# GpSimd makes eleven of the sample's low weight halves, and VectorE's places take prompt rows

## The edit

Low halves 24, 27, 29, 31, 33, 37, 39, 41, 43, 45 and 47 of the sample are made by GpSimd, with a semaphore of their own. Ahead of each, GpSimd first issues gathers for six rows beyond those that VectorE has taken where it would have made the half; then it waits for the high half. In the lists of counts VectorE takes more rows: nine in place of eight at five points of the mixer's outputs, four in place of three or two at eight points of the cross inputs, and (7, 8, 7, 5) in place of (7, 7, 7, 3) at the last four. An unused semaphore goes.

```diff
+    ASIDE = (24, 27, 29, 31, 33, 37, 39, 41, 43, 45, 47)
...
+    def is_aside(self, h):
+        return h >= 2 * W_END and h - 2 * W_END in self.ASIDE
+
+    def wait_low(self, eng, h):
+
+        if self.is_aside(h):
+            eng.wait_ge(self.aside_done, sum(self.is_aside(x) for x in range(h + 1)))
+        else:
+            eng.wait_ge(self.lo_done, self.made(h))
...
-    def split_lo(self, dve, h):
+    def split_aside(self, pool, bg):
+
+        for h, rows in self.rows_by.items():
+            bg.pool(pool, min(rows + bg.K - 3, bg.end))
+            pool.wait_ge(self.hi_done, h + 1)
+            pool.tensor_tensor(self.lo[:, h % 2], self.raw[:, h % 2], self.hi[:, h % 2].bitcast(F32),
+                               ALU.subtract).then_inc(self.aside_done, 1)
+        self.rows_by = {}
+
+    def split_lo(self, dve, h, bg=None):
         if h >= self.n or self.is_loaded(h):
+            return
+        if self.is_aside(h):
+            self.rows_by[h] = bg.done
             return
...
-                    bg.dve(dve, 4 if (j, c) == (2, 1) else 8)
-                    st.split_lo(dve, h + 2)
+                    bg.dve(dve, 4 if (j, c) == (2, 1) else 9)
+                    st.split_lo(dve, h + 2, bg)
...
+            st.split_aside(pool, bg)
             bg.pool(pool)
...
             for h in range(2, 10):
-                bg.dve(dve, 3 if h % 2 == 0 else 2)
-                st.split_lo(dve, H + h)
+                bg.dve(dve, 3 if h % 2 == 0 or q.first else 4)
+                st.split_lo(dve, H + h, bg)
...
             for h in range(10, 14):
-                bg.dve(dve, 7 if h < 13 else 3)
-                st.split_lo(dve, H + h)
+                bg.dve(dve, (7, 8, 7, 5)[h - 10])
+                st.split_lo(dve, H + h, bg)
```

More of the change, by code:

```diff
@@ L169, in __init__ @@
         self.loaded = [m.kept(f"w_loaded{i}") for i in range(2)]
-        self.hi_done, self.lo_done = m.kept("w_hi_done"), m.kept("w_lo_done")
+        self.hi_done, self.lo_done, self.aside_done = m.kept("w_hi_done"), m.kept("w_lo_done"), m.kept("w_lo_aside_done")
+        self.rows_by = {}
         self.lo_stored, self.lo_loaded = ([m.kept(f"w_lo_{x}{i}") for i in range(2)] for x in ("stored", "loaded"))
@@ L180, in made @@
     def made(self, h):
-        return sum(not self.is_loaded(x) for x in range(h + 1))
+        return sum(not self.is_loaded(x) and not self.is_aside(x) for x in range(h + 1))
+    def is_aside(self, h):
[5 more added lines that the diff above has]
+            eng.wait_ge(self.lo_done, self.made(h))
     def of_slot(self, h, kind):
@@ L194, in rest @@
             return
-        sp.wait_ge(self.lo_done, self.made(h))
+        self.wait_low(sp, h)
         if self.is_stored(h):
@@ L230, in wait @@
         else:
-            pe.wait_ge(self.lo_done, self.made(h))
+            self.wait_low(pe, h)
 class Outputs:
@@ L1146, in mixer_outputs @@
         o, o2, o3 = (Outputs(nc, ctx, x) for x in ("attn_o", "sg_o", "mix_o"))
-        sg_ready, sg_done, tmp_done = m.sem("sg_ready"), m.sem("sg_done"), m.sem("sg_tmp")
+        sg_ready, sg_done = m.sem("sg_ready"), m.sem("sg_done")
         NO = 2 * NT
@@ L1241, in each @@
                             bg.dve(dve, 1)
-                    st.split_lo(dve, h + 3)
+                    st.split_lo(dve, h + 3, bg)
                     if j == 0 and c == 0:
@@ L1875, in _ @@
                 bg.dve(dve, ROWS_XO)
-                st.split_lo(dve, H0 + 2 * c + 2)
+                st.split_lo(dve, H0 + 2 * c + 2, bg)
                 for t in range(NT):
@@ L1885, in _ @@
                 if c == 0:
-                    st.split_lo(dve, H0 + 3)
+                    st.split_lo(dve, H0 + 3, bg)
             norm.step(dve, NT - 1, G)
@@ L1889, in _ @@
             turn.dve(dve)
-            st.split_lo(dve, H0 + 5)
+            st.split_lo(dve, H0 + 5, bg)
             dve.wait_ge(small_in, 64)
```

## The program it belongs to

```python
def encoder_layer(x, mem, ...):
    h = rmsnorm(x, norm_mix_g)
    q, k, v, z_sg, gate_logits = jnp.split(h @ w_in, IN_SPLITS, axis=-1)
    ...
    attn_branch = block_attention(q, k, v) @ w_attn_o
    sg_branch = spatial_gating(jax.nn.gelu(z_sg), sg_norm_g, sg_w, sg_b) @ w_sg_o
    x = x + (g_attn * attn_branch + g_sg * sg_branch) @ w_out
    x = x + cross_attention(rmsnorm(x, norm_xa_g), rmsnorm(mem, norm_mem_g), wq_xa, wkv_xa, wo_xa)
    x = x + peer_ffn(rmsnorm(x, norm_ffn_g), w_peer_q, peer_k1, peer_k2, expert_down, expert_up)
    return x

def peer_ffn(...):      # one block of tokens
    q1, q2 = jnp.split((xb @ w_q).reshape(n, PEER_HEADS, PEER_D_KEY), 2, axis=-1)
    ...                 # scores against the keys, top 16 of each, top 16 of the pairs
    act = jax.nn.gelu(jnp.einsum('nhkd,nd->nhk', e_down[idx], xb))
    return jnp.einsum('nhk,nhkd->nd', g * act, e_up[idx])
```

## Where the time went without the edit

| | us |
|---|---|
| median of 3 runs | 2630.54 |
| lowest, highest | 2628.7, 2637.44 |
| the profiled execution: its time | 2631.61 |
| its span | 2629.8 |

### One profiled run, no edit

How to read it: one execution, slowest core, us unless ns; L and a number is a source line. 1 busy time by engine, 2 the same in 40 slices (tenths; PEclk the granted TensorE clock), 3 DMA queues, 4 the chain that set the end, 5 groups by cost and what they waited for, 6 DMA issues and landing times.

```text
span 2629.8 us, 38758 instructions
## 1 busy us (share of the span) xinstructions
PE 2457.1 (93%) x13131; PEld 2079.6 (79%) x13131; DVE 2203.7 (84%) x3953; ACT 1097.8 (42%) x1938; POOL 1360.0 (52%) x1054
## 2 busy tenths in 40 slices
PE   7989999899999999999986878999999999999997
PEld 5767888788876788878865667888988898988886
DVE  6355445886779897877899988999999999999999
ACT  4463444333257323333316993333333333343333
POOL 0000000315732555645754447888878877778885
PEclk9999999999999999999998999999999999999999
DMA  6735545457963897977942459999999999999997
GB/s 246 274 127 178 193 142 190 161 202 271 389 239 113 307 333 266 352 253 265 383 123 106 193 224 391 410 405 415 415 415 411 415 414 415 415 415 396 415 414 286
DMA packets 240278, 787.50 MB, mean 299 GB/s; under 512 B 21888, under 2 KB 75184, under 8 KB 219408
## 3 DMA queue, kind: packets, MB, share of 16 engines
q0 software_dynamic: 112288, 408.77, 39.8%
q1 hardware_dynamic: 127856, 377.00, 38.4%
HBM read 728.01 MB, written 57.67 MB: 299 GB/s over the span
## 4 chain that ended last, share of the span: by engine, by line
PE 38%; DVE 28%; issue 17%; DMA 8%; ACT 6%; POOL 3%; DVEq 0%; POOLq 0%; SPq 0%; ACTq 0%
PE lin L245 10%; PE lin L247 10%; PE lin L246 10%; DVE Y L2360 3%; DVE row_ring L138 2%; DMA rows<-in_up,now 2%; DVE w_lo L222 2%; DMA w_raw<-in_wall 2%; DVE rows L2347 2%; DVE w_raw L2347 2%; DMA G<-in_downT 2%; DVE low L2333 2%; DVE low L2338 2%; ACT row_ring L1811 1%; ACT w_hi L214 1%
## 5 line engine op out<-in xcount | busy, mean ns | idle before, releaser
L150 POOL DMA_INDIRECT row_ring<-in_down,IDX x256 | 359.4, 1404 | 316.5 <-DVE dots L138 243.3
L222 DVE TENSOR_TENSOR w_lo<-w_raw,w_hi 128x2048 fp32r<-128x2048 f32 x100 | 230.1, 2301 | 234.9 <-ACT w_hi L214 225.0
L245 PE MATMUL lin<-w_hi,T_hi 128*128 128x512 f32 x976 | 389.1, 399 | 15.9 <-DVE w_lo L222 7.9
L247 PE MATMUL lin<-w_hi,T_lo 128*128 128x512 f32 x976 | 388.6, 398 | 0.0
L246 PE MATMUL lin<-w_lo,T_hi 128*128 128x512 f32 x976 | 386.4, 396 | 0.0
L214 ACT ACTIVATE w_hi<-w_raw 128x2048 fp32r<-128x2048 f32 x116 | 221.9, 1914 | 364.3 <-PE lin L247 342.1
L2237 POOL DMA_INDIRECT rows<-in_up,now x192 | 311.3, 1621 | 66.0 <-issue 54.9
L245 PE MATMUL lin<-w_hi,c_hi 128*128 128x512 f32 x768 | 307.6, 401 | 20.9 <-DVE c_lo L2373 20.9
L138 DVE CUSTOM_DVE_ANT_0 row_ring<-row_ring,H 128x1024 f32<-128x1024 f32 x256 | 306.8, 1237 | 24.0 <-DMA row_ring<-in_down,IDX 23.2
L2237 POOL DMA_INDIRECT w_raw<-in_up,now x192 | 281.9, 1468 | 85.2 <-issue 43.0
L245 PE MATMUL tr<-T_hi,w_hi 128*128 128x384 f32 x896 | 304.4, 340 | 3.1 <-DVE low L2333 3.1
(11 more groups left out here) (296 smaller groups left out, 5263.9 us busy)
## 6 DMA issues: line engine op xcount, KB each, us to landing
w_raw<-in_wall SPq DMA_DIRECT2D x116, 1024.0 KB
row_ring<-in_up SPq DMA_DIRECT2D x128, 512.0 KB
G<-in_downT SPq DMA_DIRECT2D x112, 512.0 KB
wd<-dense_gates SPq DMA_DIRECT2D x32, 768.0 KB
weight_rests<-w_lo SPq DMA_DIRECT2D x16, 1024.0 KB, 5.1
w_lo<-weight_rests SPq DMA_DIRECT2D x16, 1024.0 KB, 4.9
dense_gates<-peer SPq DMA_DIRECT2D x6, 2048.0 KB, 7.2
dense_gates<-w_raw SPq DMA_DIRECT2D x6, 2048.0 KB, 6.3
```

Source lines behind the costliest of these rows:

```text
L150: pool.indirect_dma_start(self.ring[:, r % self.K, :], None, self.table, bass.IndirectOffsetOnAxis(ap=self.IDX[:, r:r + 1], axis=0)).then_ ...
L222: dve.tensor_tensor(self.lo[:, h % 2], self.raw[:, h % 2], self.hi[:, h % 2].bitcast(F32), ALU.subtract).then_inc(self.lo_done, 1)
L245: pe.matmul(out, lhs[0], rhs[0], start=start, stop=False, skip_group_check=True)
L247: return pe.matmul(out, lhs[1], rhs[0], start=False, stop=stop, skip_group_check=True)
```

## Measured

The edit cost 1.3% of the run time.

The kernel after takes 2665.05 us (median of 4 runs, 2662.73 to 2667.31) against 2631.69 us beside it (the median of four runs of the kernel before, the three of the table and one more): a ratio of 1.0133, with a 95% interval of 1.0118 to 1.0149. It is slower by 33 us.

What follows compares the result with a forecast made beforehand. The prediction took the last matmul of the peer query to bound routing's gain at 5.3 us, and raw load, high half and low half in series to set the cross inputs; +9 less 5.3 gave about +4: 2634 us, 2624 to 2645.

Steps and rivals of the forecast that it cites:

- a gain of 5.3 us in routing: Routing: the sums of T_hi and T_lo move from 1340.0 to about 1334.7 us, at most 5.3 us, however many rows go.
- a cost of 9 us upstream: Upstream of routing: slower halves, longer weight loads and rows ahead of TensorE's work, less two savings, sum to +9 us.
- the loop of raw load, high half, low half: Cross inputs, odd slot: GpSimd's slower subtraction (2.0 us) and a begun gather (0.7) delay halves 37, 39 and 41: +8 us.
- 2.2 us gained where VectorE no longer makes half 43: Cross inputs: VectorE no longer makes half 43 ahead of the transposes: -2.2 us.
- 2 us for gathers: Weight loads: twelve more gathers of 0.5 MB lengthen them: +2 us.
- 2.3 us for rows ahead of TensorE's work: Mixer's outputs: two of the added rows stand ahead of work that TensorE waits for: +2.3 us.
- -1: Ahead of cross attention: one low half less for VectorE to make: -1 us.

## Review

### Why the prediction was wrong: the price was GpSimd's time and VectorE's standstill, not a later low half

The prediction was no measurable change, +4 us, from a gain of 5.3 us in routing less a cost of 9 us upstream; measured was +33 us. The main cause is that GpSimd's time was taken from the gathers of rows that VectorE waits for, which cost 21 us; the second is that VectorE and GpSimd hold each other up where both read SBUF, which cost about 14 us more. The prediction had a term for neither.

**The gain was sized rightly.** It was argued that, however many rows leave the routing stage, the sums of T_hi and T_lo wait there for the last matmul of the peer query, so that only TensorE's own wait of 3.16 us and the 2.1 us between matmul and sums can be had. From the start of half 57 to the sums the kernel took 30.96 us before and 25.50 us after: 5.5 us. The rest of the time taken off VectorE became a wait of 20.88 us. With the eleven halves made by nobody and the rows moved, the kernel took 2628.59 us against 2630.24, a ratio whose interval contains 1: even a subtraction that costs nothing would not have made this change pay.

**The direction upstream was right, its size wrong by a factor of five.** From the start of half 24 (mixer's outputs) to that of half 57 (end of the peer query) the kernel after loses 43.7 us where 9 were summed. (That is of the two profiled executions. The one after was 4.9 us ahead when it reached half 24, before any changed instruction, so 43.7 less 5.5 comes to more than the 33 us of the medians.)

**The step that failed first is the mechanism of that cost.** The prediction charged GpSimd's slower subtraction to the loop of raw load, high half, low half: 2.7 us a half, 8 us for three, as the next raw load waits for the low half. The duration was near (4.64 us measured, 4.3 estimated), and it is true that the halves became late: in the cross inputs they were done 6.0 to 11.3 us behind their high halves, up to 6.8 us of it spent in GpSimd's queue behind gathers. TensorE even waited 13.6 us for three of GpSimd's halves. But with TensorE and the loads let go at the high half, and GpSimd subtracting something else beside them, the kernel still took 2669.55 us (61.9 us of subtractions, 51.0 in the changed kernel). With fills (GpSimd writes zeros and reads nothing) it was 19.7 us slower than before where the halves came late and 21.3 us slower where they did not (59.8 and 52.7 us of fills). So the lateness cost nothing beyond the noise of some 7 us; where it was gone, TensorE waited about as long for work of VectorE.

**The main cause is that GpSimd's time was not free.** It gathers the rows, and it gathers them at nearly the pace at which VectorE takes them. In the cross inputs it was already busy for 46.90 of 72 us; the subtractions and the gathers of more rows filled it, and the chain that ended last ran over GpSimd alone from 1053 to 1118 us. VectorE then waited for rows, and behind it in program order stood the even low halves, the evictions and the softmax that TensorE needs. Measured: fills that read nothing from SBUF, in the place of the subtractions and 5.5 us long, bring 2649.91 us against 2628.59 us with nothing there. The same with five short fills and no half late: 2652.0 us, 21.3 us over its own before. The fills of these two runs take 60 and 53 us of GpSimd, the subtractions of the change 51. So of the 33 us about 21, or a little less, go to GpSimd's occupation.

**The second cause is that VectorE stood still while GpSimd subtracted.** The prediction counted 2.2 us gained where VectorE no longer makes half 43. In fact an instruction of VectorE with two operands in SBUF that met a subtraction hardly moved until it was over, 5.5 us in place of 1.2 for a row: VectorE lost 4.3 us to save 2.3. Beside fills no row took over 1.27 us. With subtractions in place of fills the kernel is 13.7 us slower (from 2649.91, +19.7 over its before, to 2665.05, +33.4) although they keep GpSimd for less time. The Trainium skill, "SBUF — State Buffer", section "Who interferes with whom", says that a VectorE instruction with two SBUF inputs contends with a GpSimd instruction that reads SBUF and not with one that only writes; the traces here agree, 5.5 us beside reading and 1.2 us beside writing.

**The signs were in the profile of before.** Rows of VectorE that met GpSimd's bfloat16 products in routing had taken 2.94 and 2.16 us in place of 1.22, and the first stood among the rows that the prediction read (1308.39 us) without the question why it was long. GpSimd's instruction beside it (timeline; it ended 1.1 us before the row did):

```profile
1308.19 2.05 POOL L2081 TENSOR_TENSOR pick<-pick,id_b 128x1024 bf16<-128x1024 bf16 x1
```

And in the mixer's outputs the timeline showed gathers of 1.99 us one behind another, from 936.79 us on, twice as long as others.

**The moved rows were under-priced too.** With VectorE making all halves and only the counts changed, the kernel took 9.1 us more (interval 3 to 17), where the prediction's terms for the rows, 2 us for gathers and 2.3 us for rows ahead of TensorE's work less the 5.3 us of routing, come to a gain of 1 us. It also counted twelve more gathers where the change moves 16 rows. From the start of half 24 on, the profiled execution lost 6.1 us in the mixer's outputs, 6.8 us in the keys and values of the cross inputs and 3.5 us in the peer query, and got 5.5 us back in routing. In the keys and values a pair of halves now has seven rows in place of five: with two low halves that is 12.6 us of VectorE (an estimate from 1.14 us a row and 2.3 us a half), more than the 11.8 us that such a pair took before. The halves alone, with the old rows, cost 18.7 us (13 to 24), where the prediction's terms for them (+8, -2.2, -1) come to 4.8. The two make 27.8 of the 33.4 us; the 5.6 us that are left lie within the noise of the three runs.

How far the standstills and the late rows overlap in the changed kernel was not taken apart further; the split of 21 and 14 us (they add up to the way from 2628.59 us, with nothing in place of the subtractions, to 2665.05) holds for the order in which the runs add them. Nor was it tried to put the subtractions elsewhere between the gathers.

### What to carry to other kernels

An engine at half its time is not free if it feeds the one that is to be relieved: here 53 to 60 us of GpSimd work that read nothing, put between the gathers that VectorE waits for, cost about 21 us. Before moving elementwise work from VectorE to GpSimd, look in the trace for VectorE instructions that are longer than their kind and see what GpSimd does beside them; here, where both sides had two operands in SBUF, the two engines held each other up, and a VectorE instruction of 1.2 us took 5.5 us. Find first what the freed time can buy (here 5.5 us, by the next wait behind it), since that bounds the gain before any cost is known.

### What the runs showed of the hardware

- A float32 subtraction of 128x2048 took 4638 ns on GpSimd (mean of 11) and 2301 ns on VectorE (mean of 100, before). The Trainium skill, "GPSIMD Engine Reference", section "3.1 Elementwise — side-by-side cycle accounting", gives 4497 ns and 2293 ns for an addition of that size; the trace agrees within 4%. A fill of 128x2048 took 1813 ns on GpSimd.
- VectorE's row product (L138, a custom instruction with two SBUF operands) and its subtraction hardly moved beside a GpSimd tensor_tensor for as long as that ran (rows of 5.5 to 6.2 us in place of 1.22, a low half of 6.31 in place of 2.3). In the run with two subtractions of 1024 columns one behind the other, GpSimd's second one mostly took 3.2 to 3.4 us in place of 2.4.
- VectorE's instructions that took one operand from PSUM kept their pace (eight took 5.36 us beside a subtraction, 5.35 us before). One that scales a single operand in SBUF by a value per partition (the probabilities of cross attention, 128x256) was held too: 5.00 us beside a subtraction, with the halves alone moved, where it took 0.35 us in the kernel before.
- GpSimd's gather of a row took 0.95 us (median of some 40 in the kernel before, from 860 to 1330 us) where hardly any row product or low half of VectorE ran beside it, and 1.98 us (median of some 60) where they ran nearly all along. With the 0.30 us between gathers that is 2.28 us, the time of two rows at 1.14 us. Whether a shared path or the queue of transfers makes it so was not tried.
- TensorE's clock fell behind its waits. Two stretches of 5 us in the cross inputs after (us, busy, granted clock, DMA share, GB/s):

```profile
1065.00:1070.00 5.00, 2.15 (x10) 0.63 0.44 123
1070.00:1075.00 5.00, 5.00 (x32) 0.69 0.88 323
```

  TensorE was busy for 2.15 us of the first and was granted 0.63 of full speed in the mean, a mix of the two levels 2.4 and 1.2 GHz; it then worked without a gap for 5 us at 0.69. From 1030 to 1180 us a matmul of 128x512 took 632 ns (median) at the lower level and 396 ns at the upper. Over the 72 us from 1043 us on it was granted 0.88, and 1.00 in the kernel before. So part of the cost of a wait is paid behind it, in slower matmuls.
